# Chunks freed by their last product, modulation turned behind units, and context's queries left out

## The diff under test

The last product of a chunk raises `stream.used` itself, and whoever waits for that product waits for `used`; the engine's own wait and increment go. The sums of modulation are turned behind the first units of the projection that follows, not ahead of them. In the second block context's part of the eight query tiles is not computed, and of the small columns context's decays (32 columns) are computed but not its latent queries; the small columns are grouped as 416 and 320. The store and the later load of the small columns are two transfers each. The same signalling is also put into `project_mix`.

```diff
@@ Beside
-        self.products = kit.counter("products", u)
+        self.products = kit.counter("products", u - len(self.groups))
+        self.chunk_ends = {first + len(us) - 1: i for i, first, us, _ in self.groups}
+    def wait_product(self, eng, u):
+        if u in self.chunk_ends:
+            eng.wait_ge(self.stream.used, self.chunk_ends[u] + 1)
+        else:
+            eng.wait_ge(self.products.sem, self.products(u + 1 - len([v for v in self.chunk_ends if v < u])))
...
                     if k1 == nk:
-                        ins.then_inc(self.products.sem, 1)
+                        if u in self.chunk_ends:
+                            ins.then_inc(self.stream.used, 1)
+                        else:
+                            ins.then_inc(self.products.sem, 1)
                         if behind and u in behind:
                             behind[u]()
...
-            pe.wait_ge(self.products.sem, self.products(first + len(us)))
-            pe.sem_inc(self.stream.used, 1)
@@ Modulation
-        ins.then_inc(self.summed.sem, 1)
-
-    def used(self, pe, g):
-        pe.wait_ge(self.summed.sem, self.summed(g + 1))
-        pe.sem_inc(self.stream.used, 1)
+        ins.then_inc(self.stream.used, 1)
@@ project_mix
-                        if done == NK:
+                        if done == NK and t < TX - 1:
                             ins.then_inc(products.sem, 1)
-                    if done == NK:
-                        pe.wait_ge(products.sem, products(TX * (g + 1)))
-                        pe.sem_inc(stream.used, 1)
-                    else:
-                        ins.then_inc(stream.used, 1)
+                    ins.then_inc(stream.used, 1)
@@ opening
                 if i == R - 2:
                     modulation.product(pe, 0)
-                    modulation.used(pe, 0)
             modulation.product(pe, 1)
             modulation.turn(pe, 0)
-            modulation.used(pe, 1)
-            modulation.turn(pe, 1)
@@ first_layer
+            turned_behind = {0: 1} | {u + j: g for u, gs in modulated.items() for j, g in enumerate(gs)}
...
                         for g in gs:
                             modulation.product(pe, g)
-                        for g in gs:
-                            modulation.used(pe, g)
-                            modulation.turn(pe, g)
...
-                flow.tensor(pe, {first[BG]: turn_rows, first[BV]: mix} | {u: modulate(gs) for u, gs in modulated.items()})
+                flow.tensor(pe, {first[BG]: turn_rows, first[BV]: mix} | {u: modulate(gs) for u, gs in modulated.items()},
+                            behind={u: lambda g=g: modulation.turn(pe, g) for u, g in turned_behind.items()})
...
-                    for g in modulated.get(u, ()):
-                        modulation.keep_row(act, g)
...
                     flow.scalar(act, u)
+                    if u in turned_behind:
+                        modulation.keep_row(act, turned_behind[u])
@@ load_matrices_second
-    m["in_first"] = Matrix(stream, w, columns(0, DN_QKV) + columns(OFF_SMALL, OFF_GATE), KD)
+    m["in_first"] = Matrix(stream, w, columns(0, DN_QKV) + [(OFF_SMALL, N_OWN), (OFF_SMALL + N_OWN, N_SMALL - N_OWN)], KD)
@@ project_and_convolve
+    for c in range(NT):
+        parts = ((SEG_C, 0, CTX), (SEG_X, CTX, SEQ))
+        for seg, h0, n in parts[1:] if c < HEADS else parts:
+            units.append((c, seg, h0, n))
...
+        def covered(c):
+            return (SEG_X, SEQ) if c < HEADS else (2, L)
...
+                half = covered(c)[1] // 2
                 for b in range(2):
-                    ins = nc.tensor.matmul(kit.ps[:, RING + b, 0:L // 2], kit.part("ones"), sq[:, c % 2, b * (L // 2):(b + 1) * (L // 2)], start=True, stop=True)
+                    ins = nc.tensor.matmul(kit.ps[:, RING + b, 0:half], kit.part("ones"), sq[:, c % 2, b * half:(b + 1) * half], start=True, stop=True)
...
+        def small_columns(s):
+
+            return N_DECAYS if s < TC else small_groups[s // TA][1]
...
-                src = tile(c)[:, tap:tap + L]
+                src = tile(c)[:, at - 2 + tap:at - 2 + tap + n]
@@ delta_net
-            sp.dma_start(s_park, small[:, :, :]).then_inc(parked.sem, 16)
+            sp.dma_start(s_park[:, 0:TC, N_OWN:], small[:, 0:TC, N_OWN:]).then_inc(parked.sem, 16)
+            sp.dma_start(s_park[:, TC:, N_DECAYS:], small[:, TC:, N_DECAYS:]).then_inc(parked.sem, 16)
```

More of the change, by code:

```diff
@@ L339, in tensor @@
                         halves[u]()
-            pe.wait_ge(self.products.sem, self.products(first + len(us)))
-            pe.sem_inc(self.stream.used, 1)
     def scalar(self, act, u):
         _, _, _, put = self.flat[u]
-        act.wait_ge(self.products.sem, self.products(u + 1))
+        self.wait_product(act, u)
         put(act, self.bank(u)).then_inc(self.taken.sem, 1)
@@ L349, in vector @@
         _, _, _, put = self.flat[u]
-        dve.wait_ge(self.products.sem, self.products(u + 1))
+        self.wait_product(dve, u)
         put(dve, self.bank(u)).then_inc(self.taken.sem, 1)
@@ L363, in __init__ @@
         self.last_columns = max(g for g in range(G) if g not in self.gates)
-        self.summed = kit.counter("ada_summed", G)
         self.kept = kit.counter("ada_kept", G)
@@ L409, in keep @@
     def keep(self, act, g):
-        act.wait_ge(self.summed.sem, self.summed(g + 1))
+        ((i, _, _),) = self.groups[g][2]
+        act.wait_ge(self.stream.used, i + 1)
         self.kit.nc.scalar.activation(self.quarters[:, g % 2, :], self.kit.ps[:, 6 + g % 2, :], ACT.Copy).then_inc(self.kept.sem, 1)
@@ L1395, in project_mix @@
     late_ready = kit.counter("late_ready", 1)
-    products = kit.counter("products", total)
+    products = kit.counter("products", total - len(matrix.groups))
     taken = kit.counter("taken_dve", total)
@@ L1463, in dve_program @@
                     u = TX * g + t
-                    dve.wait_ge(products.sem, products(u + 1))
+                    if t < TX - 1:
+                        dve.wait_ge(products.sem, products(u + 1 - g))
+                    else:
+                        dve.wait_ge(stream.used, matrix.groups[g][2][-1][0] + 1)
                     dst = x[:, t, n0:n0 + nn]
@@ L2151 @@
 OFF_GATE = OFF_SMALL + N_SMALL
+N_DECAYS = 32
+N_OWN = N_DECAYS + 384
 Q_RANK, KV_RANK, ROPE = 384, 256, 64
@@ L2352, in project_and_convolve @@
     n_small = TA * len(small_groups)
+    units = []
+    for c in range(NT):
+        parts = ((SEG_C, 0, CTX), (SEG_X, CTX, SEQ))
+        for seg, h0, n in parts[1:] if c < HEADS else parts:
+            units.append((c, seg, h0, n))
+    UC = len(units)
+    last_of = {c: u for u, (c, _, _, _) in enumerate(units)}
     with ExitStack() as st:
@@ L2361, in bank, with wait_product, signal_product @@
             return u % RING
-        products = kit.counter("products", 2 * NT + n_small)
-        taken = kit.counter("taken_act", 2 * NT + n_small // 2)
+        def covered(c):
+            return (SEG_X, SEQ) if c < HEADS else (2, L)
+        chunk_ends = {last_of[(n0 + nn) // P - 1]: i for n0, nn, ((i, _, _),) in conv_groups}
+        chunk_ends |= {UC + TA * j + TA - 1: i for j, (_, _, ((i, _, _),)) in enumerate(small_groups)}
+        products = kit.counter("products", UC + n_small - len(chunk_ends))
+        def wait_product(eng, u):
+            if u in chunk_ends:
+                eng.wait_ge(stream.used, chunk_ends[u] + 1)
+            else:
+                eng.wait_ge(products.sem, products(u + 1 - len([v for v in chunk_ends if v < u])))
+        def signal_product(ins, u):
+            if u in chunk_ends:
+                ins.then_inc(stream.used, 1)
+            else:
+                ins.then_inc(products.sem, 1)
+        taken = kit.counter("taken_act", UC + n_small // 2)
         taken_small = kit.counter("taken_dve", n_small // 2)
@@ L2383, in free @@
             def free(u):
-                if u >= RING and u - RING < 2 * NT:
+                if u >= RING and u - RING < UC:
                     pe.wait_ge(taken.sem, taken(u - RING + 1))
                 elif u >= RING:
-                    s = u - RING - 2 * NT
+                    s = u - RING - UC
                     if s % 2 == 0:
-                        pe.wait_ge(taken.sem, taken(2 * NT + s // 2 + 1))
+                        pe.wait_ge(taken.sem, taken(UC + s // 2 + 1))
                     else:
@@ L2396, in sum_squares @@
                     pe.wait_ge(rooted.sem, rooted(c))
+                half = covered(c)[1] // 2
                 for b in range(2):
-                    ins = nc.tensor.matmul(kit.ps[:, RING + b, 0:L // 2], kit.part("ones"), sq[:, c % 2, b * (L // 2):(b + 1) * (L // 2)], start=True, stop=True)
+                    ins = nc.tensor.matmul(kit.ps[:, RING + b, 0:half], kit.part("ones"), sq[:, c % 2, b * half:(b + 1) * half], start=True, stop=True)
                 ins.then_inc(lengths.sem, 1)
+            u = 0
             for n0, nn, ((i, _, _),) in conv_groups:
@@ L2403, in tensor @@
```

(69 more changed lines are left out.)

## What the kernel has to compute

```python
h_c = modulate(ctx, norm1_g, mod_c[0], mod_c[1])      # 256 tokens
h_x = modulate(x, norm1_g, mod_x[0], mod_x[1])        # 512 tokens
qkv_c, z_c, al_c, be_c, cq_c, ckv_c, kr_c, gt_c = split(h_c @ w_in, IN_OFFSETS)
qkv_x, z_x, al_x, be_x, cq_x, ckv_x, kr_x, gt_x = split(h_x @ w_in, IN_OFFSETS)
# deltanet_inputs: 5-tap convolution over tokens, silu, q and k to unit length
o_dn_c, s_fwd, s_bwd = deltanet_bidir(*deltanet_inputs(qkv_c, ...), zero_state, zero_state)
o_dn_x, _, _ = deltanet_bidir(*deltanet_inputs(qkv_x, ...), s_fwd, s_bwd)
k_c, v_c = mla_keys_values(ckv_c, kr_c, ...)
k_x, v_x = mla_keys_values(ckv_x, kr_x, ...)
q_x = mla_queries(cq_x, ...)
# the context's own outputs (o_dn_c, q_c, ...) are used by no later block: DEPTH_2 = 1
```

## Baseline

| what | value |
|---|---|
| median of three runs | 3143.83 us |
| span of the profiled execution (slowest core) | 3143.3 us |
| PE busy | 2878.8 us, 92% |
| DVE busy | 1176.7 us, 37% |
| ACT busy | 672.4 us, 21% |
| 1112 to 1204 us | PE busy 91.31, DVE 67.16, ACT 40.79 of 92 us |
| 1204 to 1294 us | PE busy 90.00, DVE 81.43, ACT 48.08 of 90 us |
| 2260 to 2470 us | PE busy 195.66 of 210 us, DMA 75 GB/s |
| 2515 to 3143 us | PE busy 573.01 of 628 us, DMA share 0.99, 419 GB/s |

### One profiled run, no edit

The page is one execution under the profiler, slowest core; times in us unless marked ns, Lnnn a source line. Parts: engine busy times, 40 slices in busy tenths (PEclk is TensorE's granted clock), DMA queues, the critical chain, the costliest instruction groups (busy, mean ns, idle before and its releaser), DMA issues. The chain is left out here.

```text
span 3143.3 us, 42897 instructions
## 1 busy us (share of the span) xinstructions
PE 2878.8 (92%) x18239; PEld 1669.4 (53%) x18239; DVE 1176.7 (37%) x2249; ACT 672.4 (21%) x1532; POOL 295.2 (9%) x383
## 2 busy tenths in 40 slices
PE   6999998999898899998999979799999699999998
PEld 3344574446576465557898833565444444444443
DVE  1052461096344169834656665441012311111111
ACT  2111341101233155413333214331001100000000
POOL 0000020000001000002666400100000000000000
PEclk9999999998897999999999999899999799999999
DMA  8431003142000321001011142104210399999998
GB/s 270 160 134 54 1 35 120 41 99 64 1 1 34 130 90 46 35 12 45 30 37 33 33 149 87 48 1 179 96 60 21 134 427 426 427 426 427 427 426 361
DMA packets 136560, 442.23 MB, mean 141 GB/s; under 512 B 29634, under 2 KB 41350, under 8 KB 108589
## 3 DMA queue, kind: packets, MB, share of 16 engines
q1 hardware_dynamic: 136370, 439.48, 36.3%
HBM read 428.70 MB, written 10.76 MB: 140 GB/s over the span
## 5 line engine op out<-in xcount | busy, mean ns | idle before, releaser
L333 PE MATMUL banks<-weight_ring,rows_turned 128*128 128x512 f32 (+1 forms) x1576 | 680.3, 592 | 30.9 <-DMA weight_ring<-in_w_in 14.7
L333 PEld LDWEIGHTS banks<-weight_ring,rows_turned 128*128 128x128 f32 x1576 | 300.2, 196 | 403.7 <-issue 390.1
L2410 PE MATMUL banks<-rows_turned,weight_ring 128*128 128x256 f32 (+1 forms) x768 | 252.8, 489 | 1.6 <-PEq L1363 1.3
L2410 PEld LDWEIGHTS banks<-rows_turned,weight_ring 128*128 128x128 f32 x768 | 147.1, 192 | 100.5 <-issue 85.7
L3936 PE MATMUL banks<-weight_ring,chosen_turned 128*64 128x512 f32 (+1 forms) x696 | 174.5, 558 | 10.3 <-DMA weight_ring<-in_w_up 6.6
L3936 PE MATMUL banks<-expert_weights_early,chosen_turned 128*64 128x512 f32 (+1 forms) x672 | 169.3, 558 | 11.6 <-DMA expert_weights_early<-in_w_up 8.0
L1431 PE MATMUL banks<-weight_ring,mix_turned 128*128 128x512 f32 x320 | 138.8, 594 | 4.2 <-DMA weight_ring<-in_l_w_out 2.5
L4038 DVE TENSOR_TENSOR hidden<-hidden,banks 128x512 f32<-128x512 f32 (+1 forms) x24 | 14.0, 639 | 325.6 <-PE banks L3936 325.6
L333 PE MATMUL banks<-weight_ring,branch_turned 128*128 128x512 f32 x256 | 112.8, 594 | 1.9 <-PE banks L333 1.2
L3936 PEld LDWEIGHTS banks<-weight_ring,chosen_turned 128*64 128x64 f32 x696 | 62.3, 137 | 97.8 <-issue 94.0
L3936 PEld LDWEIGHTS banks<-expert_weights_early,chosen_turned 128*64 128x64 f32 x672 | 60.8, 137 | 95.3 <-issue 91.7
(11 more groups left out here) (541 smaller groups left out, 4489.2 us busy)
## 6 DMA issues: line engine op xcount, KB each, us to landing
weight_ring<-in_w_gate SPq DMA_DIRECT2D x29, 1408.0 KB, 17.2
weight_ring<-in_w_up SPq DMA_DIRECT2D x29, 1408.0 KB, 15.1
expert_weights_early<-in_w_gate SPq DMA_DIRECT2D x28, 1408.0 KB, 19.0
expert_weights_early<-in_w_up SPq DMA_DIRECT2D x28, 1408.0 KB, 16.4
expert_weights_early<-in_w_down SPq DMA_DIRECT2D x36, 1024.0 KB, 17.0
weight_ring<-in_w_down SPq DMA_DIRECT2D x35, 1024.0 KB, 17.6
weight_ring<-in_l_w_in SPq DMA_DIRECT2D x15, 2048.0 KB, 8.4
weight_ring<-in_w_in SPq DMA_DIRECT2D x13, 2048.0 KB, 7.8
```

Of the source, the lines that this page charges most:

```text
L333: ins = kit.nc.tensor.matmul(self.bank(u), lhsT, rhs, start=(k == 0), stop=(k == nk - 1))
L2410: ins = nc.tensor.matmul(kit.ps[:, bank(u), 0:n], w[:, k, f * P:(f + 1) * P], hT[:, k, h0:h0 + n], start=(k == 0), stop=(k == KD - 1))
```

## Timing with the edit

New time over old: 0.9877, so faster.

The changed kernel takes 3104.49 us, the median of four runs (3098.93 to 3106.68); the kernel before, beside it, 3143.54 us. The ratio is 0.9877, with a 95% interval from 0.9864 to 0.9889: about 39 us faster, 11 us short of the forecast and just outside its range. The profiled execution is the fastest of the four, with a span of 3097.1 us.

What follows compares the result with a forecast made beforehand. TensorE was taken to bound the second block's first projection, where the change acts. The terms summed as 40 + 9 + 2 - 1 = 50 us, giving 3093 us, 8 times in 10 between 3085 and 3103.

Steps and rivals of the forecast that it cites:

- Context's queries and small columns left out: Second block's first projection, 1112 to 1384 us: 29.7 us from 256-column products, 3.9 from length sums, 6.4 from small projection; together 40 us.
- TensorE still sets the pace in the query tiles, and VectorE just keeps up: Second block's query tiles: TensorE takes about 7.9 us a tile, VectorE, cut to 512 of 770 elements, about 7.2 us.
- The removed waits of TensorE for its own last product: Waits of 5.7 us ahead of projections and 1.9 us ahead of the modulation, with a few uncounted: about 9 us go.
- The turns behind units: Modulation sums turned behind the next projection's units: hides some of TensorE's waits for ScalarE's copies, about 2 us gained.
- The savings reach the end through the expert stage: From 2515 us expert weights fill the DMA engines at 419 GB/s; stream starts when the program arrives, so earlier savings reach the end.
- The store and load of the small columns in two transfers each: The parking transfers of the small columns, split in two, add at most 1 us.
- The rival named beforehand: Expert stream, not TensorE, sets the end and does not start earlier: time stays 3143 us; chance of within 0.2% 0.02.

## Afterwards

### Why the prediction fell short

The kernel became 39 us faster (3104.49 us after 3143.54 us) where 50 us (3093 us) were forecast. The cause of the shortfall is one step: the turning of the modulation sums behind the next projection's units (a unit is the product for one tile of 128 tokens), put at 2 us gained, costs about 11 us. With the turns alone put back ahead of the projections and all else of the change kept, the kernel took 3093.37 us, 11.1 us less than the changed one. The three parts, taken from runs that differ by one part each, add up to what was measured: 39.0 us for context's part and 11.8 us for the signalling gained, 11.1 us for the turns lost, 39.7 us in all. That the kernel with turns ahead lands on the forecast 3093 us is in part luck: it has none of the 2 us that the turns were to gain, and the signalling gave more than forecast.

- **Context's queries and small columns left out (forecast 40 us).** Right. With this part alone the kernel took 3105.13 us against 3144.14 us, 39.0 us less; in its trace 36.3 us of the gain lie in the stage itself. In TensorE's busy time over the whole change the 256-column products gave 31.1 us (forecast 29.7), the length sums 3.4 (3.9), the small projection 7.5 (6.4). The 32-column records of the small projection took 3.7 us for 32, 0.116 us each, where 0.15 was assumed. The 512-column products took 2.7 us more in the same count (168.7 to 171.4 us), which the forecast had not. Together that is 39.3 us, and the stage became 39.4 us shorter.
- **TensorE still sets the pace in the query tiles, and VectorE just keeps up.** Right, and nearer than forecast. A query tile takes TensorE 7.73 us in the steady part of the changed kernel, where 7.9 were forecast, and VectorE is busy for 0.49 + 3.11 + 3.35 + 0.69 = 7.64 us of it, where 7.2 were forecast (the terms given there add up to 7.1). Most of the miss is the four steps of the convolution that follow its first: 2.8 us were forecast, scaled with the number of elements from 1.02 us each at 770, and they took 3.1. One tile of the changed kernel in the timeline, other engines left out:

```profile
1145.77 0.49 DVE L2507 TENSOR_SCALAR conv_room<-qk,conv_w_turned 128x512 f32<-128x512 f32 x1
1145.80 7.03 PE L2438 MATMUL banks<-rows_turned,weight_ring 128*128 128x512 f32 x16
1146.29 3.12 DVE L2509 SCALAR_TENSOR_TENSOR conv_room<-qk,conv_w_turned,conv_room 128x512 f32<-128x512 f32 x4
...
1149.33 3.35 DVE L2518 RECIPROCAL conv_room<-conv_room 128x512 f32<-128x512 f32 x1
...
1152.67 1.03 PE L2425 MATMUL banks<-conv_room,constants 128*128 128x256 f32 x4
1152.71 0.69 DVE L2521 SCALAR_TENSOR_TENSOR qk<-qk,conv_room 128x512 f32<-128x512 f32 x1
```

- **The removed waits of TensorE for its own last product (forecast 9 us).** Right in kind, and near in size: two kernels that differ by this signalling alone took 3105.13 and 3093.37 us, 11.8 us apart, with intervals of their ratios to the kernel before that do not meet. The trace before lists 30 such waits, 9.4 us in all. Whether they are worth 9 or 12 us these runs can't tell, as part of the difference between the two traces is a longer time for the same records.
- **The turns behind units (forecast 2 us gained).** Wrong, and this is the step that failed. It was read from TensorE's waits for ScalarE's copies, without asking what the same stretch waited for last.

  Four projections of the first layer follow the products of a pair of modulation chunks. The ring has three slots: two hold the pair, and the slot for the next projection's weights comes free only when the projection before has ended. Its load is issued then (at 57.58 us for the first pair), and from the pair's first product to the next projection 7.9 to 8.3 us pass at the first three places and 8.7 to 9.1 us at the fourth, with the turns ahead or behind. Before, the pair's products (3.6 us), their turns and a rest of waiting filled that time; after, the products and 4.3 to 5.4 us of idle time.

  The turns, 0.8 us for a group of columns and 1.9 us for a group of gates, now run between units, where TensorE is otherwise busy: 7 x 0.8 + 4 x 1.9 = 13.2 us. Only the two groups that stand alone ahead of their projection got something back, 2.7 us each, since no load is waited for there (4.54 us ahead of the projection became 1.85); with the 1.9 us of the turn behind, each saves 0.8 us, and these 1.6 us are what the forecast 2 us come to. So the moved work accounts for 13.2 - 5.4 = 7.8 us.

  The transposes of rows after these projections start at 271.8 us with the turns ahead and at 283.9 us with them behind, 12.1 us apart. Of the other 4.3 us, about 2 are a longer time for the same records in the four projections, and some 1.3 are there before the first pair; whether the moved turns cause these the runs do not show.

  With the turns of the four pairs alone put back ahead the kernel took 3093.46 us, so the pairs carry the loss. With the column turns of the pairs made twice, ahead, the transposes moved by 0.8 us, not by the 5.7 us of the extra work, and the kernel took 3092.66 us: there the turns are free.
- **The savings reach the end through the expert stage.** Right: from the first product of that stage to the last, 3139.5 - 2489.2 = 650.3 us before and 3093.4 - 2443.1 = 650.3 us after.
- **The store and load of the small columns in two transfers each (forecast at most 1 us lost).** No run shows this by itself; it is contained in the 39.0 us.
- **The rival named beforehand**, an expert stream that would not start earlier, did not come about. A loss in the first layer, where the transposes start 7.8 us later than before the change (283.9 against 276.1 us), was in no rival.

The Trainium skill, DMA: Bandwidth & Descriptors, Rules for kernel authors, says to issue a transfer early, compute, and wait for it late. The traces agree: before, the turns were such computing, between the issue at 57.58 us and the wait's end at 65.65 us, and the change took it out.

### What to carry to other kernels

Before work is moved out of a gap, ask what ends the gap. If it is a transfer that starts from a fixed event, such as the release of a ring slot, work inside the gap is free and moving it behind costs its full length; doubling that work is a cheap test of it. Letting the last product raise the slot's semaphore itself, in place of a wait and a separate increment, removes a wait that the trace lists at some 0.3 us a chunk, and showed no such price. Once TensorE's work in a stage is cut, look at the next engine: here VectorE stands at 7.64 of 7.73 us a tile, so by that a further cut of the query products alone would bring almost nothing, at most 0.1 us a tile; it was not tried.

### What the runs showed of the hardware

Behind most of these gaps the granted clock of TensorE is below full, but the gap's length does not settle it. The stretches are the first 9 us or so of the projection behind the pair of gates and of the next one: span, busy time of each engine, granted clock, DMA share, GB/s. First the kernel with turns ahead, then the changed kernel:

```profile
102.80:112.00 9.20, 9.20 (x22) 4.18 (x23) 0.00 (x0) 1.03 (x2) 0.00 (x0) 1.00 1.05 387
138.40:147.40 9.00, 8.94 (x14) 3.85 (x15) 0.00 (x0) 0.00 (x0) 0.00 (x0) 0.67 1.05 388
```

```profile
106.30:116.00 9.70, 9.63 (x16) 3.90 (x16) 0.00 (x0) 0.00 (x0) 0.00 (x0) 0.73 1.05 387
148.80:157.80 9.00, 9.00 (x20) 4.07 (x20) 0.00 (x0) 0.14 (x1) 0.00 (x0) 0.81 1.04 387
```

And the kernel before, at the projection behind the pair of gates:

```profile
103.00:112.00 9.00, 9.00 (x19) 3.75 (x18) 0.00 (x0) 0.59 (x1) 0.00 (x0) 0.81 1.05 388
```

With the gate turns ahead, TensorE waited 0.17 us before the projection at 102.78 us, kept its full clock, and the four units took 27.7 us; with them behind, it stood idle for 4.33 us, the mean grant of the first stretch was 0.73, a mix of the levels of 1.2 and 2.4 GHz, and the units took 30.6 us without the two turns (106.37 to 140.80 us less 3.8). But the kernel before, with the same turns ahead and no wait listed just before this projection, was granted 0.81 and took 29.2 us. Elsewhere the difference has the other sign: after 2.40 us of waiting the grant was 0.67, after 4.35 us at the same projection of the changed kernel 0.81. So the length of the wait alone does not tell what it costs. Over all four projections after pairs the changed kernel takes about 2 us longer than the one with turns ahead, part of the 12.1 us between their transposes.

The Trainium skill, TensorE: Matmul & The Clock Gate, Loop structure matters more than you think, says that matmuls that follow each other closely keep the clock up and that a wait for a transfer lets it drop to half. The traces agree in one pair (0.73 from 106.3 us after 4.33 us of idle time, 1.00 after 0.17 us), and the 0.81 of the kernel before, after no such wait, shows that it is not the whole of it.

A second point: kernels with the same code between the first layer's attention and the second block's projection need not take the same time there. From the start of that attention to the first product of that projection the kernel before took 1112.7 - 346.0 = 766.7 us and the one with the second block's part alone, which has the same code there, 1108.0 - 348.1 = 759.9 us, with a granted clock of 0.86 and 0.88 in its slowest part (726 to 1093 us and 729 to 1089 us). A difference of a few microseconds between two traces must be read from the stage that was changed, not from the span.
